# Softmax division on GpSimd and an even 96/96 key split in the attention of a streaming encoder

## The chip, the cores and the metric

The kernel runs on one core of a Trainium2 chip. The metric is the device time of the whole program in microseconds (us). Engines: TensorE (PE; its weight loads are shown apart as PEld), VectorE (DVE), ScalarE (ACT), GpSimd (POOL), SyncE (SP).

## The reference

A two-layer encoder step on 16 meta tokens, 512 new frames and 64 frames of a running stream, all in fp32. What matters here is the attention of each layer: 16 query heads in 2 groups of 8 share one key/value head each, in chunks of 64 frames that see their own chunk and the two before it.

```python
def sink_softmax(s, sink):
    m = jnp.maximum(jnp.max(s, axis=-1, keepdims=True), sink)
    e = jnp.exp(s - m)
    return e / (jnp.sum(e, axis=-1, keepdims=True) + jnp.exp(sink - m))
...
    s = jnp.einsum('nbqhgd,nbkhd->nbhgqk', qb, kb).astype(jnp.float32) * ATTN_SCALE
    s = jnp.where(valid[None, :, None, None, None, :], s, NEG_BIG)
    p = sink_softmax(s, sink)
    o = jnp.einsum('nbhgqk,nbkhd->nbqhgd', p.astype(v.dtype), vb)
```

The rest of a layer (a wide input projection, two convolution branches, gates, an output projection and a convolutional feed-forward) is matrix work with weights streamed from HBM, 174 panels per layer.

## The kernel before, in words

Every engine runs its own hand-written program; semaphores order them. The attention stage of a layer handles 10 chunks n = 0 to 9 (9 is the running stream) times 2 key heads v, 20 items in all. Chunks 0, 1 and 2 have 16, 80 and 144 keys, chunks 3 to 9 have 192. One item holds 8 query heads of 64 frames as four matrices of 128 rows.

The steps of an item (n, v), with the lines of the profile of before:

- POOL, `stage`: copies the item's queries into a zero-padded block, in two copies of 64 partitions (L410, L411), as soon as the scores of the item two places earlier are done.
- PE, `scores` (L555): four products of 128 query rows with the item's keys, into one of two pairs of PSUM banks.
- DVE, `maxima`: the row maxima (L1221) and two small operations on them (L1226, L1228).
- ACT, `exps` (L840, L843): the exponentials, written to SBUF with their sums; it waits until the transposes of the item two places earlier have read that buffer.
- DVE, `denominators`: adds the sink (L1243), takes the reciprocal (L1245), and multiplies all probabilities by it, one operation of 128 x (4 x keys) (L1248).
- PE, `turn` (L570, L572): transposes the four probability matrices into PSUM banks 4 and 5: keys 0 to 127 into bank 4, the rest into bank 5. It waits for the division and for the copies of the turn before, which used the same banks.
- ACT, `copy_first` (L854), copies bank 4 to SBUF, DVE, `copy_rest` (L1237), bank 5.
- PE, `values` (L588): multiplies the values with the transposed probabilities: four matmuls for the first block of keys, four for the second.
- ACT, `outputs_hi` (L862), and DVE, `outputs_lo` (L1256), split the result into two parts.

The items are pipelined by the order in which each engine's program is written. PE does, for chunk n: scores (n, 0), values (n-2, 1), turn (n-1, 0), scores (n, 1), values (n-1, 0), turn (n-1, 1). DVE's order, which matters below:

```python
            def attention(n):
                if has(n - 1):
                    denominators(n - 1, 0)
                if has(n):
                    maxima(n, 0)
                if has(n - 1):
                    copy_rest(n - 1, 0)
                    denominators(n - 1, 1)
                if has(n - 2):
                    outputs_lo(n - 2, 1)
                if has(n):
                    maxima(n, 1)
                if has(n - 1):
                    outputs_lo(n - 1, 0)
                    copy_rest(n - 1, 1)
```

So `copy_rest` of one item always stands right before `denominators` of the next. After the last chunk, `attention_end` fills PE's waits with parts of the next weight panel (L476). Before the stage, the values are transposed into tiles of 128 and 64 keys per chunk (`v_blocks`, L667, copied by DVE, L1212).

Of the kernel before, what the change touches and what calls it, by code (L numbers as in the profile page):

```python
# [25 lines left out]
ALU = mybir.AluOpType  # L26
# [4 lines left out]
DEPTH, D_MODEL, SEQ, N_META, DEC_SEQ, CHUNK, WINDOW, PAST = 2, 1024, 512, 16, 64, 64, 128, 128  # L31
HEAD_DIM, N_HEADS, N_KV, ROT, THETA = 64, 16, 2, 16, 500000.0
D_FF, SC_K, CF_K, FFN_K, EPS = 2816, 3, 31, 3, 1e-5
TP = N_META + SEQ
TOK = TP + DEC_SEQ
HALF = TOK // 2
KT = D_MODEL // 128
# [3 lines left out]
N_CHUNK = 1 + SEQ // CHUNK  # L41
# [32 lines left out]
CHUNKS = N_CHUNK + 1  # L74


O_KD, O_VV, O_QS, O_P, O_PT1, O_PT2 = 0, 1440, 3488, 4512, 6048, 7072
# [55 lines left out]
def chunk_span(c):  # L133

    if isinstance(c, int):
        if c == CHUNKS - 1:
            return TP, TP, WINDOW + DEC_SEQ
        if c == 0:
            return 0, 0, N_META
        if c < 3:  # L140
            return N_META + CHUNK * (c - 1), 0, N_META + CHUNK * c
    return c * CHUNK + (N_META - CHUNK), c * CHUNK + (N_META - 3 * CHUNK), 3 * CHUNK


def it2(l, n, v):

    return l * 16 + n * 2 + (v - 4)


def v_blocks(j):  # L150

    if j == 0:
        return [(0, 128)] + [(chunk_span(c)[1], 128) for c in range(3, N_CHUNK)]
    return [(chunk_span(c)[1] + 128, CHUNK) for c in range(3, N_CHUNK)] + [(TP, DEC_SEQ), (128, N_META)]


def has(c):
# [11 lines left out]
def encoder(nc, weights, xt, vecs, consts, kcache, vcache, cfhist, spill, y, kp, vp, scp, cfp, ffp, ks, vs):  # L169
# [12 lines left out]
    X = sb("x_q_merged", [128, KT, TOK])  # L182
# [9 lines left out]
    sums, rinv = sb("exp_sums", [128, N_KV, 4]), sb("inv_den", [128, N_KV, 4])  # L192
# [8 lines left out]
    PS = ctx.enter_context(nc.psum_tensor("ps", [128, 8, 512], F32))  # L201

    def view(off, n):
        return scr[:, off:off + n]
# [5 lines left out]
    VV = view(O_VV, 2048).rearrange("p (c j n) -> p c j n", c=8, j=2)  # L210
    ident, ones = con[:, CON["ident"]:CON["ident"] + 128], con[:, CON["ones"]:CON["ones"] + 128]
# [53 lines left out]
    kv_out = sem("kv_out")  # L265
# [11 lines left out]
    qrot = sem("qrot")  # L277
# [9 lines left out]
    qs_done = sem("qs_done")  # L287
    s_done = sem("s_done")
    nm_done = sem("nm_done")
    mx_done = sem("mx_done")  # L290
    es_done, p_done = sem("es_done"), sem("p_done")
    t_done = sem("t_done")
    pt1_done, pt2_done = sem("pt1_done"), sem("pt2_done")
    den_done, rinv_done = sem("den_done"), sem("rinv_done")
    pn_done, o_done = sem("pn_done"), sem("o_done")
# [52 lines left out]
    def _(pool):  # L348
        def plain():

            nc.gpsimd.sem_inc(carrier, 1)


        pool.dma_start(vs[:, 0:WINDOW - DEC_SEQ, :], vcache[:, DEC_SEQ:WINDOW, :]).then_inc(vs_out, 16)
        for l in range(DEPTH):

# [37 lines left out]
                if m < KT - 1:  # L394
                    partners(m % 2)

            def stage(c, n):

                q0 = chunk_span(c)[0]
                for v in range(N_KV):  # L400
                    if isinstance(c, int) and c == 0:
                        pool.wait_ge(qrot, l * KT + (4 * (v + 1) + 2))
                    pool.wait_ge(s_done, l * 20 + n * 2 + v + 1)
                    plain()
                    dst = view(O_QS + 512 * v, 512).rearrange("p (i n) -> p i n", i=4)
                    if isinstance(q0, int):
                        src = X[:, 4 * v:4 * v + 4, q0:q0 + 64]
                    else:
                        src = X[:, 4 * v:4 * v + 4, bass.ds(q0, 64)]
                    nc.gpsimd.tensor_copy(dst[0:64, :, 0:64], src[0:64, :, :])  # L410
                    nc.gpsimd.tensor_copy(dst[64:128, :, 64:128], src[64:128, :, :]).then_inc(qs_done, 1)  # L411

            for c in range(3):
                stage(c, c)
            with pool.Fori(3, N_CHUNK) as c:
                stage(c, c)
            stage(CHUNKS - 1, CHUNKS - 1)

            pool.wait_ge(krot, l * 2 + 2)
            pool.wait_ge(cache_in, l * 32 + 32)  # L420
# [6 lines left out]
                               KD[r, v, TP + DEC_SEQ:TP + DEC_SEQ + WINDOW]).then_inc(kv_out, 16)  # L427
            pool.wait_ge(d_out, d_ready(l, D_V + 1))
            plain()
            pool.dma_start(vp[bass.ds(l, 1), 0:64, :].rearrange("l p n -> (l p) n"), VV[64:128, 6, 0, :]).then_inc(kv_out, 16)  # L430
            pool.dma_start(vp[bass.ds(l, 1), 64:128, :].rearrange("l p n -> (l p) n"), VV[0:64, 6, 1, :]).then_inc(kv_out, 16)
            pool.dma_start(vs[bass.ds(l, 1), WINDOW - DEC_SEQ:WINDOW, :].rearrange("l p n -> (l p) n"),
                           VV[0:64, 7, 1, :]).then_inc(kv_out, 16)

# [29 lines left out]
    def _(pe):  # L464
# [94 lines left out]
        def turn(l, c, n, v):  # L559

            nk = chunk_span(c)[2]
            n1, n2 = min(nk, 128), max(nk - 128, 0)
            it = l * 20 + n * 2 + v
            pe.wait_ge(pn_done, it + 1)
            pe.wait_ge(pt1_done, it + 1)
            if n2:
                pe.wait_ge(pt2_done, it2(l, n, v) + 1)
            for i in range(4):
                P = view(O_P + 768 * v + 192 * i, 192)
                last = nc.tensor.transpose(PS[0:n1, 4, 128 * i:128 * i + 128], P[:, 0:n1], ident)  # L570
                if n2:
                    last = nc.tensor.transpose(PS[0:n2, 5, 128 * i:128 * i + 128], P[:, 128:nk], ident)  # L572
            last.then_inc(t_done, 1)

        def values(l, c, n, v):
            nk = chunk_span(c)[2]
            n1, n2 = min(nk, 128), max(nk - 128, 0)
            vt = v_tile(c)
            it = l * 20 + n * 2 + v
            pe.wait_ge(pt1_done, it + 2)  # L580
            if n2:
                pe.wait_ge(pt2_done, it2(l, n, v) + 2)
            pe.wait_ge(ol_done, it + 1)
            for j, (nn, o) in enumerate(((n1, O_PT1), (n2, O_PT2))):
                for r in range(2):
                    if nn:
                        probs = scr[0:nn, o + 512 * v:o + 512 * v + 512].rearrange("p (i r n) -> p i r n", i=2, r=2)[:, :, r, :]
                        last = nc.tensor.matmul(PS[64 * r:64 * r + 64, 6 + v, 0:256], VV[0:nn, vt, j, 64 * v:64 * v + 64], probs,  # L588
                                                start=(j == 0), stop=(j == (1 if n2 else 0)))
            last.then_inc(o_done, 1)  # L590
# [37 lines left out]
        for l in range(DEPTH):  # L628
# [34 lines left out]
            for j in range(2):  # L663
                pe.wait_ge(d_out, d_free(l, D_V + j))
                nc.tensor.sem_inc(carrier, 1)
                for b, (t0, n) in enumerate(v_blocks(j)):
                    last = nc.tensor.transpose(PS[0:n, 4 + 2 * ((D_V + j) % 2) + b // 4, 128 * (b % 4):128 * (b % 4) + 128],  # L667
                                               slot(O_QR, TOK, 0)[:, t0:t0 + n], ident)
# [63 lines left out]
    def _(act):  # L732
# [50 lines left out]
        for l in range(DEPTH):  # L783
# [63 lines left out]

            def copy_first(n, v):

                n1 = min(chunk_span(n)[2], 128)  # L850
                it = l * 20 + n * 2 + v
                act.wait_ge(t_done, it + 3)
                act.wait_ge(o_done, it + 1)
                nc.scalar.activation(scr[0:n1, O_PT1 + 512 * v:O_PT1 + 512 * v + 512], PS[0:n1, 4, :], ACT.Copy) \  # L854
                    .then_inc(pt1_done, 1)
# [136 lines left out]
    def _(dve):  # L992
        V = nc.vector
# [90 lines left out]
        for l in range(DEPTH):  # L1084
# [120 lines left out]
            def value_tiles():  # L1205

                for j in range(2):
                    dve.wait_ge(vt_ps, l * 2 + j + 1)
                    b0 = 4 + 2 * ((D_V + j) % 2)
                    groups = (((0, 0, 4, 128, 0), (1, 0, 3, 128, 4)), ((0, 0, 4, 64, 1), (1, 0, 3, 64, 5), (1, 3, 1, 16, 0)))[j]  # L1210
                    for b, c0, n, rows, v0 in groups:
                        last = V.tensor_copy(VV[0:rows, v0:v0 + n, j, :],  # L1212
                                             PS[0:rows, b0 + b, 128 * c0:128 * (c0 + n)].rearrange("p (t n) -> p t n", n=128))
                    last.then_inc(d_out, 1)
# [14 lines left out]

            def copy_rest(n, v):  # L1230

                n2 = max(chunk_span(n)[2] - 128, 0)
                it = l * 20 + n * 2 + v
                if n2:
                    dve.wait_ge(t_done, it + 3)
                    dve.wait_ge(o_done, it + 1)
                    V.tensor_copy(scr[0:n2, O_PT2 + 512 * v:O_PT2 + 512 * v + 512], PS[0:n2, 5, :]).then_inc(pt2_done, 1)  # L1237

            def denominators(n, v):
                nk = chunk_span(n)[2]  # L1240
                it = l * 20 + n * 2 + v
                dve.wait_ge(p_done, it + 3)
                V.tensor_tensor(sums[:, v, :], sums[:, v, :], es[:, v, :], ALU.add).then_inc(den_done, 1)  # L1243
                dve.wait_ge(den_done, it + 1)
                V.reciprocal(rinv[:, v, :], sums[:, v, :]).then_inc(rinv_done, 1)  # L1245
                dve.wait_ge(rinv_done, it + 3)
                probs = view(O_P + 768 * v, 768).rearrange("p (i n) -> p i n", i=4)[:, :, 0:nk]
                V.tensor_tensor(probs, probs, rinv[:, v, :].rearrange("p (i o) -> p i o", o=1).to_broadcast([128, 4, nk]),  # L1248
                                ALU.mult).then_inc(pn_done, 1)

            def outputs_lo(n, v):
                q0 = chunk_span(n)[0]
# [369 lines left out]
```

## Time and profile before

| | us |
|---|---|
| median of 3 runs | 2470.71 (2463.63 to 2472.2) |
| the profiled execution | 2472.28 |
| its span, first to last instruction | 2471.1 |
| PE busy | 2416.9 (98%) |
| DVE busy | 1654.5 (67%) |
| ACT busy | 862.2 (35%) |
| POOL busy | 110.1 (4%) |

Busy time is summed over the whole span; what a step costs has to be read in its stage. The attention stage lies near 200 to 281 us in the first layer and near 1423 to 1503 us in the second.

### The profile page before, as it was taken

The page shows a single profiled execution, that of the slowest core. Times are in us where ns is not written, and L with a number is a line of the kernel's source. Part 1 is how long each engine was busy: PE and PEld are TensorE (multiplying, and loading weights), DVE is VectorE, ACT ScalarE, POOL GpSimd, SP SyncE. Part 2 cuts the span into 40 slices and gives each one's busy share as a digit, 9 for nine tenths or more (in the row PEclk, how much of TensorE's full clock was granted, in tenths as well). Part 3 has the DMA queues.
Part 4 walks back from the last instruction along what each step waited for, and adds up shares of the span by engine and source line. Part 5 has one row for each costly group of instructions (what it writes and reads, how often), then busy time and mean ns, then how long its engine had stood idle before and what let it go on. Part 6 is the DMA issues. An engine that isn't in the chain of part 4 may idle for free.

```text
span 2471.1 us, 45704 instructions
## 1 busy us (share of the span) xinstructions
PE 2416.9 (98%) x17474; PEld 2365.5 (96%) x17474; DVE 1654.5 (67%) x2470; ACT 862.2 (35%) x1616; POOL 110.1 (4%) x199
## 2 busy tenths in 40 slices
PE   7999999999999999999999999999999999999997
PEld 6997899999999999999999968999999999999996
DVE  8888788876535663645788887888764357556366
ACT  4125532223523442423431264322244234334243
POOL 0022100000000000000000231000000000000000
PEclk9998999999999999999999989999999999999998
DMA  4220122222232222222232201222222322222223
GB/s 180 83 87 28 39 81 77 85 77 78 91 101 90 83 72 85 81 77 86 87 122 81 91 10 59 77 86 76 84 79 95 102 81 86 77 86 78 84 78 108
DMA packets 57368, 204.22 MB, mean 83 GB/s; under 512 B 8143, under 2 KB 8207, under 8 KB 57007
## 3 DMA queue, kind: packets, MB, share of 16 engines
q1 hardware_dynamic: 52560, 190.03, 23.2%
q0 software_dynamic: 4704, 12.79, 1.8%
q8 instruction: 68, 1.11, 0.2%
q14 instruction: 36, 0.29, 0.0%
HBM read 193.14 MB, written 8.50 MB: 82 GB/s over the span
## 4 chain that ended last, share of the span: by engine, by line
PE 94%; DVE 3%; ACT 1%; issue 1%; DMA 0%; DVEq 0%; POOL 0%; ACTq 0%; SPq 0%; POOLq 0%
PE ps L476 83%; PE ps L505 5%; PE ps L555 2%; PE ps L588 2%; PE ps L570 1%; DVE w_lo L996 1%; ACT w_hi L738 1%; PE ps L572 1%; PE ps L516 0%; DVE cf_acc L1046 0%; PE ps L667 0%; DVE xn_lo L1098 0%; DVE scratch L1010 0%; DVE x_q_merged L1480 0%; ACT xn_hi L788 0%
## 5 line engine op out<-in xcount | busy, mean ns | idle before, releaser
L476 PE MATMUL ps<-xn_hi,w_hi 128*128 128x296 f32 (+1 forms) x3584 | 779.8, 299 | 3.4 <-DVE w_lo L996 3.4
L738 ACT ACTIVATE w_hi<-raw 128x1024 fp32r<-128x1024 f32 x348 | 369.0, 1060 | 1182.8 <-PE ps L476 1116.0
L476 PE MATMUL ps<-xn_hi,w_lo 128*128 128x296 f32 (+1 forms) x3584 | 779.4, 299 | 0.0
L476 PE MATMUL ps<-xn_lo,w_hi 128*128 128x296 f32 (+1 forms) x3584 | 775.0, 298 | 0.0
L996 DVE TENSOR_TENSOR w_lo<-raw,w_hi 128x1024 fp32r<-128x1024 f32 x350 | 428.8, 1225 | 495.7 <-ACT w_hi L738 494.6
L476 PEld LDWEIGHTS ps<-xn_hi,w_hi 128*128 128x128 f32 x3584 | 583.8, 189 | 5.1 <-DVE w_lo L996 3.6
L476 PEld LDWEIGHTS ps<-xn_lo,w_hi 128*128 128x128 f32 x3584 | 583.5, 189 | 0.0
L476 PEld LDWEIGHTS ps<-xn_hi,w_lo 128*128 128x128 f32 x3584 | 580.2, 189 | 0.0
L476 PE MATMUL ps<-branch_hi,w_hi 128*128 128x296 f32 (+1 forms) x1296 | 282.7, 299 | 0.4
L476 PE MATMUL ps<-branch_hi,w_lo 128*128 128x296 f32 (+1 forms) x1296 | 281.7, 299 | 0.0
L1046 DVE SCALAR_TENSOR_TENSOR cf_acc<-glu,vec,cf_acc 128x622 f32<-128x622 f32 x352 | 280.0, 862 | 0.0
L476 PE MATMUL ps<-branch_lo,w_hi 128*128 128x296 f32 (+1 forms) x1296 | 279.9, 297 | 0.0
L476 PEld LDWEIGHTS ps<-branch_hi,w_hi 128*128 128x128 f32 x1296 | 211.1, 189 | 2.4 <-DVE w_lo L996 1.8
L476 PEld LDWEIGHTS ps<-branch_lo,w_hi 128*128 128x128 f32 x1296 | 210.7, 189 | 0.0
L476 PEld LDWEIGHTS ps<-branch_hi,w_lo 128*128 128x128 f32 x1296 | 209.7, 189 | 0.0
L1425 DVE SCALAR_TENSOR_TENSOR scratch<-scratch,vec 128x594 f32<-128x594 f32 x176 | 147.2, 837 | 37.6 <-ACT scratch L957 30.9
L1471 DVE TENSOR_TENSOR x_q_merged<-x_q_merged,ps 128x592 f32 (+1 forms) x48 | 36.7, 765 | 134.0 <-PE ps L476 123.2
L957 ACT ACTIVATE scratch<-scratch,vec 128x594 f32<-128x594 f32 x88 | 70.0, 795 | 161.1 <-DVE scratch L1448 97.0
L1032 DVE SCALAR_TENSOR_TENSOR cf_acc<-glu,vec,cf_acc (+1 forms) x128 | 110.9, 867 | 16.3 <-DVE cf_acc L1032 13.1
L555 PE MATMUL ps<-scratch 128*128 128x192 f32 (+3 forms) x320 | 63.1, 347 | 10.4 <-POOL scratch L411 5.9
L555 PEld LDWEIGHTS ps<-scratch 128*128 128x128 f32 x320 | 56.4, 226 | 12.4 <-POOL scratch L411 6.1
L505 PE MATMUL ps<-xn_hi,w_hi 128*128 128x296 f32 (+1 forms) x192 | 46.1, 323 | 15.7 <-DVE w_lo L996 11.3
(161 smaller groups left out, 2220.5 us busy)
## 6 DMA issues: line engine op xcount, KB each, us to landing
raw<-in_weights SPq DMA_DIRECT2D x350, 512.0 KB, 3.2
spill<-x_q_merged POOLq DMA_DIRECT2D x2, 2368.0 KB, 9.4
x_q_merged<-spill POOLq DMA_DIRECT2D x16, 296.0 KB, 3.1
x_q_merged<-in_xt SPq DMA_DIRECT2D x4, 592.0 KB, 8.1
out_y<-x_q_merged SPq DMA_DIRECT2D x8, 296.0 KB, 2.3
scratch<-scratch POOLq DMA_DIRECT2D x64, 18.5 KB, 2.7
con<-in_consts SPq DMA_DIRECT2D x1, 592.0 KB, 11.3
vec<-in_vecs SPq DMA_DIRECT2D x1, 576.0 KB, 5.6
```

The lines of the kernel that those rows point to most:

```text
L476: last = nc.tensor.matmul(out[:, h, :], a[:, s, wk], b[:, k, t0 + h * n:t0 + (h + 1) * n], start=(k == 0 and j == 0), stop=(k == nk - 1 an ...
L505: last = nc.tensor.matmul(outs[p][:, h, :], a[:, p, wk], b[:, k, t0 + h * n:t0 + (h + 1) * n], start=(k == 0 and j == 0), stop=(k == nk - ...
L555: last = nc.tensor.matmul(PS[:, 2 * v + i // 2, 256 * (i % 2):256 * (i % 2) + nk], view(O_QS + 512 * v + 128 * i, 128), keys, start=True, ...
L570: last = nc.tensor.transpose(PS[0:n1, 4, 128 * i:128 * i + 128], P[:, 0:n1], ident)
L588: last = nc.tensor.matmul(PS[64 * r:64 * r + 64, 6 + v, 0:256], VV[0:nn, vt, j, 64 * v:64 * v + 64], probs, start=(j == 0), stop=(j == (1 ...
L738: nc.scalar.activation(wh[:, s, :], raw[:, s, :], ACT.Copy).then_inc(hi_done, 1)
L957: nc.scalar.activation(dst, src[:, 0:S_OUT], ACT.Identity, bias=0.0, scale=col(l, "ffw", m * 3)) \
L996: return V.tensor_tensor(wl[:, s, :], raw[:, s, :], f(wh[:, s, :]), ALU.subtract).then_inc(lo_done, 1)
L1032: V.scalar_tensor_tensor(tile(acc, m), src, col(l, "cfw", m * CF_K + k), tile(acc, m), ALU.mult, ALU.add).then_inc(tap_glu, 1)
L1046: V.scalar_tensor_tensor(a, tile(G, 2 * g + t, k, CF_OUT), col(l, "cfw", k + (2 * g + t) * CF_K), a, ALU.mult, ALU.add).then_inc(tap_rest[ ...
L1425: V.scalar_tensor_tensor(dst, src[:, k:k + S_OUT], col(l, "ffw", m * 3 + k), dst, ALU.mult, ALU.add) \
L1471: V.tensor_tensor(halves(kept_tile(X, m, l)), halves(kept_tile(X, m, l)), d_tile(d0 + n + j, half(l)), ALU.add) \
```

## The change

The multiplication of the probabilities by their reciprocal sums moves from DVE (in `denominators`) to POOL (a new function `divide`). POOL's loop over chunks, before three unrolled chunks, a loop and a last one, is written out, and alternates the staging of an item two places ahead with the division of the present one. DVE waits for the previous division of the same buffer before it overwrites the reciprocals. The 192 keys of chunks 3 to 8 are split into 96 and 96 rows in place of 128 and 64, chunk 2's 144 into 96 and 48; chunk 9 keeps 128 and 64. The value tiles, their transposes and copies, and the two transfers that write the last values out follow that split.

```diff
+def key_split(c):
+
+    nk = chunk_span(c)[2]
+    n1 = WINDOW if isinstance(c, int) and c == CHUNKS - 1 else 96
+    return min(nk, n1), max(nk - n1, 0)
...
 def v_blocks(j):
 
     if j == 0:
-        return [(0, 128)] + [(chunk_span(c)[1], 128) for c in range(3, N_CHUNK)]
-    return [(chunk_span(c)[1] + 128, CHUNK) for c in range(3, N_CHUNK)] + [(TP, DEC_SEQ), (128, N_META)]
+        return [(0, 96)] + [(chunk_span(c)[1], 96) for c in range(3, N_CHUNK)]
+    return [(chunk_span(c)[1] + 96, 96) for c in range(3, N_CHUNK)] + [(TP, DEC_SEQ), (96, 48)]
...
+        nc.gpsimd.sem_inc(pn_done, 2)
...
-            def stage(c, n):
-
-                q0 = chunk_span(c)[0]
+            def stage(n, v):
+
+                q0 = chunk_span(n)[0]
+                if n == 0:
+                    pool.wait_ge(qrot, l * KT + (4 * (v + 1) + 2))
+                pool.wait_ge(s_done, l * 20 + n * 2 + v + 1)
+                if n:
+                    pool.wait_ge(pn_done, l * 20 + n * 2 + v)
+                plain()
+                dst = view(O_QS + 512 * v, 512).rearrange("p (i n) -> p i n", i=4)
+                src = X[:, 4 * v:4 * v + 4, q0:q0 + 64]
+                nc.gpsimd.tensor_copy(dst[0:64, :, 0:64], src[0:64, :, :])
+                nc.gpsimd.tensor_copy(dst[64:128, :, 64:128], src[64:128, :, :]).then_inc(qs_done, 1)
+
+            def divide(n, v):
+
+                nk = chunk_span(n)[2]
+                pool.wait_ge(rinv_done, l * 20 + n * 2 + v + 3)
+                pool.wait_ge(p_done, l * 20 + n * 2 + v + 3)
+                pool.wait_ge(qs_done, l * 20 + min(n * 2 + v + 3, 20))
+                plain()
+                probs = view(O_P + 768 * v, 768).rearrange("p (i n) -> p i n", i=4)[:, :, 0:nk]
+                nc.gpsimd.tensor_tensor(probs, probs, rinv[:, v, :].rearrange("p (i o) -> p i o", o=1)
+                                        .to_broadcast([128, 4, nk]), ALU.mult).then_inc(pn_done, 1)
+
+            for v in range(N_KV):
+                stage(0, v)
+            for n in range(CHUNKS):
                 for v in range(N_KV):
...
+                    if n + 1 < CHUNKS:
+                        stage(n + 1, v)
+                    divide(n, v)
...
-            pool.dma_start(vp[bass.ds(l, 1), 0:64, :].rearrange("l p n -> (l p) n"), VV[64:128, 6, 0, :]).then_inc(kv_out, 16)
-            pool.dma_start(vp[bass.ds(l, 1), 64:128, :].rearrange("l p n -> (l p) n"), VV[0:64, 6, 1, :]).then_inc(kv_out, 16)
+            pool.dma_start(vp[bass.ds(l, 1), 0:32, :].rearrange("l p n -> (l p) n"), VV[64:96, 6, 0, :]).then_inc(kv_out, 16)
+            pool.dma_start(vp[bass.ds(l, 1), 32:128, :].rearrange("l p n -> (l p) n"), VV[0:96, 6, 1, :]).then_inc(kv_out, 16)
...
         def turn(l, c, n, v):
 
             nk = chunk_span(c)[2]
-            n1, n2 = min(nk, 128), max(nk - 128, 0)
+            n1, n2 = key_split(c)
             it = l * 20 + n * 2 + v
-            pe.wait_ge(pn_done, it + 1)
+            pe.wait_ge(pn_done, it + 3)
...
-                    groups = (((0, 0, 4, 128, 0), (1, 0, 3, 128, 4)), ((0, 0, 4, 64, 1), (1, 0, 3, 64, 5), (1, 3, 1, 16, 0)))[j]
+                    groups = (((0, 0, 4, 96, 0), (1, 0, 3, 96, 4)), ((0, 0, 4, 96, 1), (1, 0, 2, 96, 5), (1, 2, 1, 64, 7), (1, 3, 1, 48, 0)))[j]
...
             def denominators(n, v):
-                nk = chunk_span(n)[2]
                 it = l * 20 + n * 2 + v
                 dve.wait_ge(p_done, it + 3)
                 V.tensor_tensor(sums[:, v, :], sums[:, v, :], es[:, v, :], ALU.add).then_inc(den_done, 1)
                 dve.wait_ge(den_done, it + 1)
+                dve.wait_ge(pn_done, it + 1)
                 V.reciprocal(rinv[:, v, :], sums[:, v, :]).then_inc(rinv_done, 1)
-                dve.wait_ge(rinv_done, it + 3)
-                probs = view(O_P + 768 * v, 768).rearrange("p (i n) -> p i n", i=4)[:, :, 0:nk]
-                V.tensor_tensor(probs, probs, rinv[:, v, :].rearrange("p (i o) -> p i o", o=1).to_broadcast([128, 4, nk]),
-                                ALU.mult).then_inc(pn_done, 1)
```

The functions `values`, `copy_first` and `copy_rest` take their two row counts from `key_split` as well.

## Rows read from the trace of the kernel before

**Rows 1.** The page: the span, and busy time, share and instructions of each engine.

```profile
span 2471.1 us, 45704 instructions
...
PE 2416.9 (98%) x17474; PEld 2365.5 (96%) x17474; DVE 1654.5 (67%) x2470; ACT 862.2 (35%) x1616; POOL 110.1 (4%) x199
```

**Rows 2.** Attention by stretches: length, busy PE, PEld, DVE, ACT, POOL; clock, DMA share, GB/s.

```profile
201.60:222.10 20.50, 18.72 (x81) 14.48 (x81) 11.10 (x35) 9.14 (x51) 5.10 (x13) 0.50 0.09 26
222.10:270.00 47.90, 47.90 (x329) 34.10 (x328) 45.36 (x110) 37.23 (x155) 19.80 (x33) 1.00 0.05 10
...
1444.10:1492.00 47.90, 47.90 (x330) 34.11 (x328) 45.46 (x111) 37.19 (x154) 20.18 (x34) 1.00 0.05 10
```

**Rows 3.** The chain of waits through attention, first layer: start, us, engine, line.

```profile
217.96 1.01 PE ps L570 x4
...
221.94 0.66 PE ps L570 x4
...
224.48 0.26 PE ps L570
...
228.99 1.30 PE ps L555 x8
...
269.93 0.26 PE ps L570
...
273.31 0.33 PE ps L570
...
277.21 0.26 PE ps L570
```

**Rows 4.** Timeline of PE's weight loads, one item: start, us, idle before.

```profile
238.36 0.14 PEld L570 LDWEIGHTS ps<-con,scratch 128*128 128x128 f32 x1 [0.38 <-DVE scratch L1248]
...
241.27 0.19 PEld L588 LDWEIGHTS ps<-scratch 64*64 64x64 f32 x4 [0.38 <-issue]
241.85 0.14 PEld L570 LDWEIGHTS ps<-con,scratch 128*128 128x128 f32 x1 [0.39 <-DVE scratch L1248]
```

**Rows 5.** Timeline of DVE in the same item.

```profile
239.50 0.68 DVE L1237 COPY scratch<-ps 64x512 f32<-64x512 f32 x1
240.10 0.14 DVE L1243 TENSOR_TENSOR exp_sums<-exp_sums,sink_exp 128x4 f32<-128x4 f32 x1
240.28 0.18 DVE L1245 RECIPROCAL inv_den<-exp_sums 128x4 f32<-128x4 f32 x1
240.49 0.96 DVE L1248 TENSOR_TENSOR scratch<-scratch,inv_den 128x768 f32<-128x768 f32 x1
```

**Rows 6.** Timeline of all engines at the stage's start.

```profile
199.31 0.78 DVE L1183 TENSOR_TENSOR x_q_merged<-x_q_merged,scratch 128x592 f32<-128x592 f32 x1
...
200.27 1.20 POOL L410 COPY scratch<-x_q_merged 64x256 f32<-64x256 f32 x1 [7.21 <-DVE x_q_merged L1183]
...
201.52 0.40 POOL L411 COPY scratch<-x_q_merged 64x256 f32<-64x256 f32 x1
201.58 0.35 DVE L1228 TENSOR_TENSOR sink_diff<-neg_max,neg_sink 128x4 f32<-128x4 f32 x1
...
201.97 0.40 PE L555 MATMUL ps<-scratch 128*128 128x16 f32 x1 [2.88 <-POOL scratch L411]
```

**Rows 7.** POOL's groups by line and shape, whole span: busy us, mean ns of one.

```profile
L410 POOL COPY scratch<-x_q_merged 64x256 f32 x24 | 16.8, 699 | 56.7 <-PE ps L555 56.7
...
L411 POOL COPY scratch<-x_q_merged 64x256 f32 x24 | 9.6, 401 | 1.0
...
L370 POOL MEMSET scratch<- 128x1024 f32 x2 | 2.3, 1145 | 0.0
...
L1593 POOL MEMSET const-float32-0.0<- 128x1 f32 x1 | 0.1, 99 | 0.4 <-issue 0.4
```

**Rows 8.** Two stretches by themselves: columns as in rows 2.

```profile
198.00:201.60 3.60, 1.06 (x8) 0.97 (x8) 3.46 (x7) 2.40 (x3) 1.28 (x2) 1.00 0.00 0
270.00:273.40 3.40, 2.27 (x17) 1.19 (x17) 3.12 (x8) 2.70 (x12) 0.00 (x0) 1.00 0.07 12
```

More of the change, by code:

```diff
@@ L395, in _ @@
                     partners(m % 2)
-            def stage(c, n):
-                q0 = chunk_span(c)[0]
-                for v in range(N_KV):
[L401 to L417, printed above, removed]
+            def stage(n, v):
[10 more added lines that the diff above has]
+                nc.gpsimd.tensor_copy(dst[64:128, :, 64:128], src[64:128, :, :]).then_inc(qs_done, 1)
@@ L571, in turn @@
                 if n2:
-                    last = nc.tensor.transpose(PS[0:n2, 5, 128 * i:128 * i + 128], P[:, 128:nk], ident)
+                    last = nc.tensor.transpose(PS[0:n2, 5, 128 * i:128 * i + 128], P[:, n1:nk], ident)
             last.then_inc(t_done, 1)
         def values(l, c, n, v):
-            nk = chunk_span(c)[2]
-            n1, n2 = min(nk, 128), max(nk - 128, 0)
+            n1, n2 = key_split(c)
             vt = v_tile(c)
@@ L848, in copy_first @@
             def copy_first(n, v):
-                n1 = min(chunk_span(n)[2], 128)
+                n1 = key_split(n)[0]
                 it = l * 20 + n * 2 + v
@@ L1230, in copy_rest @@
             def copy_rest(n, v):
-                n2 = max(chunk_span(n)[2] - 128, 0)
+                n2 = key_split(n)[1]
                 it = l * 20 + n * 2 + v
```

## The prediction

> **What bounds the kernel now.** I read the page first: the span is 2471.1 us, TensorE (PE) is busy 98% of it, VectorE (DVE) 67% and GpSimd (POOL) 4% [rows 1]. On a share alone, work moved from DVE to POOL looks free and useless at once. But the change lies wholly in the attention stage, so its price is read there. The stage has two halves by clock [rows 2]: from 201.60 to 222.10 us the granted clock is 0.50 (1.2 GHz) and the first, short chunks run; from 222.10 to 270.00 it is 1.00 (2.4 GHz), PE is busy 47.90 of 47.90 us, DVE 45.36, POOL 19.80. The second layer repeats this (47.90 and 45.46). So PE is full and DVE nearly so; which of them sets the pace?
>
> The chain of waits answers it [rows 3]. Call one pass over a chunk and a key head an item; PE does scores, values of an older item, then the eight transposes ("turn") of the item in between. From the first transpose at 224.48 to the one at 269.93 lie 13 items, 45.45/13 = 3.50 us each, and every piece of the chain is PE's: scores (1.30), values and transposes. DVE is in no link of it. The weight loads do show an idle time of 0.38 and 0.39 us "until L1248", the division [rows 4]: that is tempting, but PE itself was streaming the values then, so a faster division there buys nothing.
>
> **The loop that lies just under it.** Before a turn can start, the previous turn's result must be copied out of its two PSUM banks, and DVE does that copy (L1237) in program order right ahead of this item's denominators and division. So there is a loop from turn to turn through DVE: the turn starts at 238.36 [rows 4]; the copy starts at 239.50, the add of the sums at 240.10, the reciprocal at 240.28, ended at 240.46 [rows 5]. That is 2.10 us. Then the division, 240.49 to 241.45 [rows 5], and the next turn at 241.85 [rows 4]. The loop takes about 3.14 us with 0.05 us to wake PE, and PE's own work 3.50: the loop has about 0.36 us to spare. The change puts a slower engine into exactly this loop.
>
> **The change part by part.** *Division on POOL.* DVE's 0.96 us leaves the loop; in its place stand a semaphore to POOL, the multiplication there, and a semaphore to PE. The first handover: DVE's L1183 ends at 199.31 + 0.78 = 200.09 and POOL starts at 200.27, 0.18 us. The second: POOL's L411 ends at 201.52 + 0.40 = 201.92 and PE loads at 201.97, 0.05 us [rows 6]. So the new loop is 2.10 + 0.18 + 0.05 = 2.33 us plus the multiplication D.
>
> D has no row: POOL runs no operation with two inputs here. Lower end: the same operation on DVE, 0.96 us [rows 5]. Upper end: POOL's undisturbed copy takes 0.401 us for 256 elements [rows 7]; three times that for 768 elements and twice for two inputs is 2.41 us. Nearer prices take a fixed part of 0.099 us off (the one-element memset): the copy then costs (0.401 - 0.099)/256 = 1.18 ns an element, the memset of 1024 (1.145 - 0.099)/1023 = 1.02 ns [rows 7]. If two inputs need two passes of that, D = 0.10 + 768 x 2.36 ns = 1.91 or 0.10 + 768 x 2.04 ns = 1.67 us. I take the middle, 1.8 us.
>
> The Trainium skill speaks against this part: GPSIMD Engine Reference, section on elementwise cycle accounting, advises VectorE for two-input elementwise work and gives 4497 ns on GpSimd for 2048 fp32 elements. No run here shows it; an estimate from it is 4497 x 768/2048 = 1.69 us, and with that the sum below would come out 3 us lower.
>
> The loop is then 2.33 + 1.8 = 4.13 us, longer than PE's 3.50, and PE waits 0.63 us an item. Per layer: 12 intervals between turns with 192 keys, 12 x 0.63 = 7.6 us. The interval 224.48 to 227.97 (144 keys, 576 elements, D = 0.10 + 576 x 2.2 ns = 1.37, loop 3.70) grows by 0.2. The last two, 269.93 to 273.31 to 277.21, were 3.38 and 3.90 [rows 3] and become 4.13 each: 0.75 and 0.23. Together 8.8 us, in two layers 17.6 us. In the first chunks, at half clock, turns follow each other at 3.98 us (217.96 to 221.94, [rows 3]), their divisions have 64 to 320 elements and there is no second block to copy: nothing.
>
> *What is queued behind it on POOL.* The staging of the next query block for an item two later now stands between two divisions: two copies of 0.401 us, with 0.18 us to start about 1.0 us. It begins when the division ends, as the turn does (0.05 + about 0.9 us until scores follow), so scores start at most 0.1 to 0.2 us late, inside the 0.63 us that PE has to wait anyway. POOL's sum per item is 1.0 + 0.2 + 1.8 = 3.0 us, below 4.13. The mean of 0.699 us for the first copy [rows 7] I read as copies held up beside DVE's operations with two inputs, the division above all; that cause leaves. The reverse appears: DVE's L1228 takes 0.35 us instead of 0.16 and ends at 201.93, just when POOL's copy ends [rows 6], so DVE's small operations with two inputs will be held until a division ends. They belong to maxima of later items, and the copy on the loop starts 1.14 us after the turn; the loop's own add comes 1.74 us after it, when POOL's staging is done. I cost it at nothing; without that cover it would be up to 1.8 us an item. POOL's output transfers after the last chunk start a few us later; they are awaited only eight weight pairs later.
>
> *DVE relief.* 0.96 us an item comes off an engine that is not on the chain: nothing.
>
> *96 and 96 keys.* Transposes cost by the moving columns (128 either way): nothing. In values, the second four matmuls run from 241.27 to 241.85, 0.58 us [rows 4]. One matmul of 192 columns takes 1.30/8 = 0.163 us [rows 3], so 256 take 0.217; the four go in two pairs on two column halves, 0.433 us. The rest, 0.147 us, is spent around the switch from 128-row to 64-row form. With 96 rows twice that switch can go: 0.147 us x 6 chunks x 2 heads x 2 layers = 3.5 us at most. But it comes off PE's 3.50 us, which no longer sets the pace: nothing is collected. *Value tiles:* one more small copy per layer (about 0.3 us), with the first turn more than 1 us away: nothing.
>
> The profiled execution took 2472.28 us (span 2471.1); 2472.28 + 17.6 = 2489.9, and from the median of 2470.71 the same 17.6 gives 2488.3. I say 2488.
>
> **The rivals.** *Not slower: the division stays under PE.* It decides where D falls to 1.2 us (loop 3.50), and in full at 0.96: loop 3.29, PE's item 3.35, and the time is 2470.7 - 3.5 = 2467. For it: POOL's memset handles 1024 elements in 1.145 us, so one pass over 768 is below 1 us. Against: two inputs. A change under 0.5% (12.4 us, about what a measurement of this kernel can tell from no change) needs D under about 1.63.
>
> *Dearer division.* At D = 2.41 the loop is 4.74: 12 x 1.24 + 0.6 + 1.4 + 0.8 = 17.7 us per layer, 2506. For it: a broadcast operand and an engine whose copy already runs at 1.56 ns an element with its fixed part.
>
> *The clock falls.* PE now idles 0.8 of each 4.13 us. The clock fell at 201.6 after a stretch in which PE was busy 1.06 of 3.60 us; in 270.00 to 273.40, busy 2.27 of 3.40, it stayed at 1.00 [rows 8]. The new items, 3.35 of 4.13 us busy, look like the second. If it fell for one stretch of 20.5 us per layer, as at 201.60, half of each would be lost: 20 us on top, 2508.
>
> **How the numbers follow.** The loop with D from 1.63 to 2.4: 0.60. Dearer still: 0.05. The clock: 0.05. These are slower by over 0.5%: 0.70. D under 1.63, or a loop with more slack than I read, within 0.5%: 0.27. Faster by over 0.5% would need 12.4 us where only 3.5 are to be had: 0.03. The range goes from just under the median (short D, values' saving partly collected), 2470, to the dear division or one clock fall, 2508.
>
> **What would show it.** Turn to turn at about 4.1 us in place of 3.50, with PE's wait before the first transpose released by POOL; POOL's multiplication near 1.8 us; DVE busy well below 45 of 48 us; values in about 1.0 us; staging copies at 0.40 us. I am wrong if turns still follow at 3.5 us or less (D short), or if the clock in the stage is below 1.00.

## The result and the profile after

The changed kernel takes 2477.44 us (median of 8 runs, 2476.8 to 2481.23), the kernel before 2469.69 (8 runs, 2461.25 to 2472.2): a ratio of 1.0042 with a 95% interval of 1.0031 to 1.0054. By the ratio that is slower by about 10.4 us (0.0042 x 2469.69; the two medians lie 7.75 us apart), where 17.6 were forecast; the time lies in the range of 2470 to 2508. By the prediction's own bound of 0.5% it counts as no measurable change, although the interval leaves no doubt of the sign.

The page after, span and busy time as in [rows 1]:

```profile
span 2475.8 us, 45731 instructions
...
PE 2410.8 (97%) x17474; PEld 2361.2 (95%) x17474; DVE 1629.5 (66%) x2432; ACT 860.8 (35%) x1616; POOL 149.6 (6%) x239
```

The same two stretches as in [rows 2] (length, then busy PE, PEld, DVE, ACT, POOL, the clock, the DMA share and GB/s):

```profile
201.60:222.10 20.50, 19.09 (x86) 15.00 (x86) 9.16 (x33) 9.63 (x52) 5.65 (x14) 0.52 0.08 26
222.10:270.00 47.90, 45.10 (x305) 32.30 (x304) 33.77 (x90) 34.13 (x143) 28.35 (x39) 1.00 0.00 1
```

At the full clock PE is no longer busy throughout (45.10 of 47.90), DVE fell from 45.36 to 33.77, and POOL rose from 19.80 to 28.35. No engine is full: a sign that the pace is set by a loop through several of them.

PE's weight loads (start, length, what was loaded, and in brackets the idle time before and what ended it): the first row is the turn of (2, 0), the next four are one whole item and the start of the next, the last is the turn of (9, 1).

```profile
223.80 0.12 PEld L589 LDWEIGHTS ps<-con,scratch 128*96 128x96 f32 x1 [0.56 <-POOL scratch L427]
...
242.69 0.12 PEld L589 LDWEIGHTS ps<-con,scratch 128*96 128x96 f32 x1 [0.70 <-POOL scratch L427]
...
243.68 1.27 PEld L574 LDWEIGHTS ps<-scratch 128*128 128x128 f32 x8 [0.16 <-POOL scratch L417]
245.17 0.63 PEld L606 LDWEIGHTS ps<-scratch 96*64 96x64 f32 x8 [0.23 <-issue]
246.50 0.12 PEld L589 LDWEIGHTS ps<-con,scratch 128*96 128x96 f32 x1 [0.70 <-POOL scratch L427]
...
280.83 0.14 PEld L589 LDWEIGHTS ps<-con,scratch 128*128 128x128 f32 x1 [0.39 <-POOL scratch L427]
```

From turn to turn it is now 246.50 - 242.69 = 3.81 us. The values are one form of eight loads, where [rows 4] had a switch between two. The same two turns, (2, 0) and (9, 1), in the kernel before:

```profile
224.41 0.14 PEld L570 LDWEIGHTS ps<-con,scratch 128*128 128x128 f32 x1 [0.39 <-issue]
...
277.14 0.14 PEld L570 LDWEIGHTS ps<-con,scratch 128*128 128x128 f32 x1 [0.38 <-issue]
```

From the turn of (2, 0) to that of (9, 1) the 15 intervals take 280.83 - 223.80 = 57.03 us, against 277.14 - 224.41 = 52.73 before: 4.30 us more per layer. In the second layer it is 1503.07 - 1446.04 = 57.03 against 1499.42 - 1446.70 = 52.72. Two layers: 8.6 us, most of the 10.4. The text below calls these "the 15 intervals" of a kernel.

DVE in the same item, to be laid beside [rows 5]:

```profile
243.81 0.69 DVE L1255 COPY scratch<-ps 96x512 f32<-96x512 f32 x1 [0.23 <-PE ps L591]
244.42 0.15 DVE L1260 TENSOR_TENSOR exp_sums<-exp_sums,sink_exp 128x4 f32<-128x4 f32 x1
244.60 0.18 DVE L1263 RECIPROCAL inv_den<-exp_sums 128x4 f32<-128x4 f32 x1
```

and POOL, with the division in place of DVE's L1248:

```profile
244.99 1.46 POOL L427 TENSOR_TENSOR scratch<-scratch,inv_den 128x768 f32<-128x768 f32 x1 [1.36 <-DVE inv_den L1263]
246.61 0.39 POOL L416 COPY scratch<-x_q_merged 64x256 f32<-64x256 f32 x1 [0.16 <-issue]
247.04 0.40 POOL L417 COPY scratch<-x_q_merged 64x256 f32<-64x256 f32 x1
```

Here the loop can be read off link by link: turn at 242.69, copy at 243.81, add at 244.42, reciprocal from 244.60 to 244.78, 0.21 us to POOL, division from 244.99 to 246.45, 0.05 us to PE, turn at 246.50. That is 2.35 us and the division's 1.46.

POOL's groups by shape (busy us, mean ns of one):

```profile
L427 POOL TENSOR_TENSOR scratch<-scratch,inv_den 128x768 f32<-128x768 f32 x28 | 41.0, 1465 | 42.4 <-DVE inv_den L1263 42.4
L416 POOL COPY scratch<-x_q_merged 64x256 f32<-64x256 f32 x40 | 17.7, 443 | 25.8 <-DVE x_q_merged L1201 13.6 <-ACT scratch L838 6.8 <-issue 5.1
L417 POOL COPY scratch<-x_q_merged 64x256 f32<-64x256 f32 x40 | 16.9, 423 | 1.6
...
L427 POOL TENSOR_TENSOR scratch<-scratch,inv_den 128x576 f32<-128x576 f32 x4 | 4.6, 1144 | 6.9 <-DVE inv_den L1263 6.9
```

From 576 to 768 elements the division grows from 1144 to 1465 ns: 1.67 ns an element and 0.18 us fixed.

For the totals, the clock has to be watched as well. The stretch at half clock at the start of the attention stage does not always last as long: in the profile of before it takes 20.5 us in both layers, in that of the changed kernel 20.5 us in the first and 6.8 us in the second. Runs are therefore best compared at the same mean granted clock. At 0.986 to 0.987 the changed kernel took 2481.15 and 2481.23 us, the kernel before 2470.2 to 2472.7 in the runs of all batches: some 10 us, as the ratio says.

### The profile page after: what moved, and what is told of

Same layout as the page of the kernel before. It is cut to its first block and busy times, and to the rows that moved or that the text cites. A ratio compares the mean times of both kernels' runs of the same rounds, so it can differ in the third digit from the quotient of the medians.

```text
span 2475.8 us, 45731 instructions
## 1 busy us (share of the span) xinstructions
PE 2410.8 (97%) x17474; PEld 2361.2 (95%) x17474; DVE 1629.5 (66%) x2432; ACT 860.8 (35%) x1616; POOL 149.6 (6%) x239
```

## The experiments

My theory: the loop turn, copy, denominators, division on POOL, turn sets the pace. Rivals: the 96/96 form or PE itself costs the time; POOL and DVE hold each other up; the clock takes it. Ratios are to the kernel before on the same chip, in brackets the 95% interval.

**E1, the split alone.** The kernel before with `key_split` and all that follows from it; POOL's loop and `denominators` stay as they were. Against the kernel before:

```diff
-            n1, n2 = min(nk, 128), max(nk - 128, 0)
+            n1, n2 = key_split(c)
...
-                n2 = max(chunk_span(n)[2] - 128, 0)
+                n2 = key_split(n)[1]
```

> The split into 96 and 96 keys alone; the division stays on DVE. Loop theory: PE sets the pace, the eight matmuls of values run in one form, and turns follow every 3.35 us in chunks 3 to 8 in place of 3.50; DVE, at 3.3 us an item, may hold it at 3.4. That is 2 to 3.5 us less than before, ratio 0.9986 to 0.9992. Rival (the split itself costs, by its row counts or its extra copies): turns at 3.5 us or more and a time equal to before or up to 5 us above.

Measured: 2466.7 us, 1.0013 [1.0001, 1.0025]. A miss. Turns come in pairs, 3.32 and 3.91 us around 235 us, and the 15 intervals take 270.05 - 216.79 = 53.26 us, more than before. The window, DVE and POOL of E1:

```profile
222.10:270.00 47.90, 44.85 (x320) 33.65 (x318) 44.44 (x105) 34.52 (x142) 18.12 (x29) 1.00 0.06 11
```

```profile
236.67 1.19 DVE L1254 TENSOR_TENSOR scratch<-scratch,inv_den 128x768 f32<-128x768 f32 x1
237.78 0.94 DVE L1227 TENSOR_REDUCE score_max<-ps 128x4 f32<-128x768 f32 x1
238.76 0.16 DVE L1232 SCALAR_TENSOR_TENSOR neg_max<-score_max,neg_sink 128x4 f32<-128x4 f32 x1
238.96 0.16 DVE L1234 TENSOR_TENSOR sink_diff<-neg_max,neg_sink 128x4 f32<-128x4 f32 x1
239.04 0.69 DVE L1243 COPY scratch<-ps 96x512 f32<-96x512 f32 x1
239.64 0.15 DVE L1249 TENSOR_TENSOR exp_sums<-exp_sums,sink_exp 128x4 f32<-128x4 f32 x1
239.83 0.18 DVE L1251 RECIPROCAL inv_den<-exp_sums 128x4 f32<-128x4 f32 x1
240.04 0.96 DVE L1254 TENSOR_TENSOR scratch<-scratch,inv_den 128x768 f32<-128x768 f32 x1
```

```profile
236.65 0.39 POOL L417 COPY scratch<-x_q_merged 64x256 f32 x1 [2.20 <-PE ps L562]
237.09 1.03 POOL L418 COPY scratch<-x_q_merged 64x256 f32 x1
```

PE now has idle time (44.85 of 47.90). DVE has none to give: from one division to the one after, each operation starts at most 0.04 us after the end of the one before it, and often earlier. Two items take 3.32 + 3.91 = 7.23 us. In the kernel before, DVE's operations follow each other as closely (0.03 and 0.04 us in [rows 5]), over 7.0 us for two items. So DVE was as full there as PE, and shortening PE's item alone gives nothing. The time that E1 loses on top comes from a division that starts just behind a staging copy: it takes 1.19 us in place of 0.96, 0.23 us more in every second item, and the next copy takes 1.03 in place of 0.40. The two engines hold each other. The Trainium skill says as much (SBUF — State Buffer, section "Who interferes with whom": a VectorE instruction with two SBUF inputs contends with a GpSimd instruction that reads SBUF); these rows agree.

**E2, the division on POOL alone**, keys split 128 and 64 as before (`key_split` and what follows from it undone).

```diff
-            n1, n2 = key_split(c)
...
+            n1, n2 = min(nk, 128), max(nk - 128, 0)
```

> The division on POOL alone; keys split 128 and 64 as before. Loop theory: turns follow every 3.81 us as in the changed kernel, since PE's own 3.50 us lies below the loop; time within 1 us of the changed kernel, ratio to before 1.003 to 1.005. Rival (the split is what costs): turns at 3.5 us and a ratio of 1.000. Second rival (PE's work adds to POOL's): turns at 3.95 us, ratio 1.006.

Measured: 2480.29 us, 1.0063 [1.0048, 1.0078], somewhat above the expected ratio; all its runs were at 0.987 to 0.988. The turns, in PE's weight loads of E2:

```profile
237.34 0.14 PEld L583 LDWEIGHTS ps<-con,scratch 128*128 128x128 f32 x1 [0.56 <-POOL scratch L420]
...
241.16 0.14 PEld L583 LDWEIGHTS ps<-con,scratch 128*128 128x128 f32 x1 [0.56 <-POOL scratch L420]
```

3.82 us, as after (3.81): within the loop the split is worth nothing, and PE's wait is shorter by 0.14 us (0.56 against 0.70), just because PE works that much longer. The 15 intervals take 279.40 - 222.23 = 57.17 us, as after, so the loss belongs to the division on POOL.

**E3, the loop cut by order.** The change, with DVE's `denominators` of an item put ahead of `copy_rest` of the item before; same operations, same engines.

```diff
             def attention(n):
-                if has(n - 1):
-                    denominators(n - 1, 0)
+                if isinstance(n, int) and n == 1:
+                    denominators(0, 0)
                 if has(n):
                     maxima(n, 0)
                 if has(n - 1):
-                    copy_rest(n - 1, 0)
                     denominators(n - 1, 1)
+                    copy_rest(n - 1, 0)
...
+                if has(n) and not (isinstance(n, int) and n == 0):
+                    denominators(n, 0)
+                if has(n - 1):
                     copy_rest(n - 1, 1)
```

> The changed kernel with DVE's order altered: the denominators of an item ahead of the copy of the turn before. Loop theory: that takes the copy and the wait for the turn out of the way of the division, so POOL can divide while PE still turns the item before; PE's own work sets the pace again, turns every 3.35 to 3.45 us, and the time is 2 to 4 us below before (ratio 0.998 to 0.9995), some 10 us below the changed kernel. Rival (POOL is the bound by its order of division and staging, or by the port that it shares with DVE): turns stay near 3.8 us and the ratio near 1.004.

Measured: 2467.86 us, 1.0011 [1.0000, 1.0021]. DVE and PE's weight loads of E3:

```profile
237.94 0.15 DVE L1260 TENSOR_TENSOR exp_sums<-exp_sums,sink_exp 128x4 f32<-128x4 f32 x1
238.12 0.18 DVE L1263 RECIPROCAL inv_den<-exp_sums 128x4 f32<-128x4 f32 x1
238.63 0.69 DVE L1255 COPY scratch<-ps 96x512 f32<-96x512 f32 x1 [0.33 <-PE ps L591]
```

```profile
237.43 0.12 PEld L589 LDWEIGHTS ps<-con,scratch 128*96 128x96 f32 x1 [0.39 <-POOL scratch L427]
...
240.75 0.12 PEld L589 LDWEIGHTS ps<-con,scratch 128*96 128x96 f32 x1 [0.38 <-issue]
```

The reciprocal is done before the copy starts, and turns follow at 3.32 to 3.39 us: the loop was the cause. The 15 intervals take 274.38 - 223.65 = 50.73 us, 2.0 less than before. The total didn't fall below that of before, as I had expected: 8 of its 12 runs were at a mean clock of 0.987, of before's 29 only three at 0.987 or lower. The two profiled executions, both with a half-clock stretch of 20.5 us in each layer, give 2468.74 against 2472.28: 3.5 us less. Before's profile has one more such stretch elsewhere (3.4 us from 1259.8), so part of the 3.5 can be that.

**E4, the division halved**: DVE divides two of the four matrices, POOL the other two.

```diff
-                probs = view(O_P + 768 * v, 768).rearrange("p (i n) -> p i n", i=4)[:, :, 0:nk]
+                probs = view(O_P + 768 * v, 768).rearrange("p (i n) -> p i n", i=4)[:, 2:4, 0:nk]
...
+                V.tensor_tensor(probs, probs, rinv[:, v, 0:2].rearrange("p (i o) -> p i o", o=1).to_broadcast([128, 2, nk]),
+                                ALU.mult).then_inc(pd_done, 1)
```

> The changed kernel with the division shared: DVE divides two of the four matrices right after its reciprocal, POOL the other two. Loop theory with both engines at once: POOL's share takes 0.18 + 384 x 1.67 ns = 0.82 us, the loop 2.10 + 0.21 + 0.82 + 0.05 = 3.18, so PE's 3.35 to 3.45 us sets the pace and the time is at or up to 4 us below before. Rival (operations with two inputs on DVE and POOL exclude each other): the halves follow one another, 2.10 + 0.5 + 0.2 + 0.82 + 0.05 = 3.7 us, ratio 1.003.

Measured: 2467.41 us, 1.0014 [1.0002, 1.0026], turns at 3.43 and 3.49 us. DVE's and POOL's half in E4:

```profile
237.40 0.56 DVE L1269 TENSOR_TENSOR scratch<-scratch,inv_den 128x384 f32<-128x384 f32 x1
```

```profile
237.57 1.07 POOL L428 TENSOR_TENSOR scratch<-scratch,inv_den 128x384 f32<-128x384 f32 x1 [1.37 <-DVE inv_den L1265]
```

By the fit above POOL's half would take 0.18 + 384 x 1.67 ns = 0.82 us alone (an estimate); it takes 1.07 beside DVE's half, 0.25 us more. The halves don't run one behind the other in full, which the rival's 3.7 us needed, but the loop of the expectation, with 1.07 in place of 0.82, is 2.10 + 0.21 + 1.07 + 0.05 = 3.43 us. That is one of the two measured distances, so POOL's half still sets the pace there, and the time didn't fall below before's.

**E5, split and order, division on DVE**: E3's order in E1.

> Split 96 and 96 and DVE's altered order, with the division still on DVE. The split alone left DVE without idle time, at 7.23 us for two items. Theory (DVE's own work is the bound there): the order does not shorten it, turns come at 3.5 to 3.6 us on average, ratio 1.000 to 1.002. Rival (the order is what gained in the reordered kernel, wherever the division runs): turns at 3.35 us on average as there.

Measured: 2481.61 us, 1.0052 [1.0033, 1.0071]; turns alternate between 3.33 and 4.19 us. Neither expectation was right. DVE and PE's weight loads of E5:

```profile
241.92 0.96 DVE L1254 TENSOR_TENSOR scratch<-scratch,inv_den 128x768 f32<-128x768 f32 x1
242.80 0.68 DVE L1243 COPY scratch<-ps 96x512 f32<-96x512 f32 x1
```

```profile
243.55 0.66 PEld L594 LDWEIGHTS ps<-scratch 96*64 96x64 f32 x8 [1.07 <-issue]
```

The copy now stands behind DVE's own division and ends at 242.80 + 0.68 = 243.48; the values, which need it, start at 243.55, with PE's weight loads idle for 1.07 us before them. So E3's order pays only because the division is off DVE.

**E6, a second multiplication** on POOL, by ones (it changes no value).

```diff
+                pool.wait_ge(pd_done, l * 20 + n * 2 + v + 1)
+                plain()
+                nc.gpsimd.tensor_tensor(probs, probs, ones[:, 0:4].rearrange("p (i o) -> p i o", o=1)
                                         .to_broadcast([128, 4, nk]), ALU.mult).then_inc(pn_done, 1)
```

> The changed kernel with a second multiplication on POOL, by ones, behind the division. Loop theory: the loop grows by the whole second operation and its semaphore, 3.81 + 1.46 + 0.1 to 0.2 = 5.4 to 5.5 us from turn to turn with 192 keys, some 25 us more per layer, 2525 to 2535 us. Rival (part of POOL's time is hidden, or DVE's operations held at the shared port add to it): turns below 5.2 or above 5.7 us.

Measured, one run: 2534.53 us. POOL and a turn in E6:

```profile
240.82 1.47 POOL L428 TENSOR_TENSOR scratch<-scratch,inv_den 128x768 f32<-128x768 f32 x1 [1.37 <-DVE inv_den L1268]
242.46 1.47 POOL L432 TENSOR_TENSOR scratch<-scratch,con 128x768 f32<-128x768 f32 x1 [0.18 <-POOL scratch L428]
```

```profile
243.98 0.12 PEld L594 LDWEIGHTS ps<-con,scratch 128*96 128x96 f32 x1 [2.35 <-POOL scratch L432]
...
249.44 0.12 PEld L594 LDWEIGHTS ps<-con,scratch 128*96 128x96 f32 x1 [2.35 <-POOL scratch L432]
```

5.46 us a turn: 3.81 and 242.46 - 240.82 = 1.64. What POOL takes longer, the item takes longer, one for one. PE sat idle for 2.35 us of each item here, and the granted clock fell to 0.50 for stretches of 3.4 us within the loop (from 232.5, 249.5 and 266.6 us in the first layer); those turns came at 6.2 to 6.3 us. So the total's place within the expected 2525 to 2535 us is in part the clock's doing; the 5.46 us of a turn are not.

**E7, the order with keys at 128 and 64** (E3 with E2's split).

> Division on POOL and the altered order, keys split 128 and 64. Theory: PE's own work is the bound and is 0.147 us an item longer without the even split: turns at 3.50 us, 1.8 us per layer more than the reordered kernel with 96 and 96, ratio to before 1.000 to 1.002. Rival (the split does nothing to PE's pace): turns at 3.35 us here too.

Measured: 2470.31 us, 1.0016 [1.0006, 1.0026]. Turns in E7's weight loads:

```profile
236.19 0.14 PEld L583 LDWEIGHTS ps<-con,scratch 128*128 128x128 f32 x1 [0.38 <-issue]
...
239.68 0.14 PEld L583 LDWEIGHTS ps<-con,scratch 128*128 128x128 f32 x1 [0.38 <-issue]
```

3.49 us, PE's own item as before; with 96 and 96 keys 3.32 to 3.39. The split is worth 0.10 to 0.17 us an item, the 0.147 of the forecast, and is collected where PE sets the pace. E7 is also the counterpart of E1: DVE is relieved of the division and PE's item is as long as before, and the 15 intervals take 274.51 - 222.24 = 52.27 us against 52.73. Shortening DVE alone gives hardly anything either.

**E8, E3 once more**, beside E7.

> The reordered kernel (division on POOL, 96 and 96) once more, for its time at equal mean clock. Theory: turns at 3.35 us again; runs with the same mean granted clock as runs of the kernel before lie 2 to 4 us below them, and the ratio of all runs depends on how often the half clock at the start of the stage lasts long. Rival (the reordered kernel loses elsewhere what the turns gain): at equal clock the times are the same.

Measured: 2468.49 us, 1.0001 [0.9990, 1.0013]; the 15 intervals take 272.77 - 222.06 = 50.71 us. At a mean clock of 0.987 its runs took 2467.5 to 2469.7 us, those of before (over all batches) 2470.2 to 2472.7. At 0.988, however, its two runs took 2466.0 and 2467.8 us, and those of before on the same chip 2465.2 to 2469.7. The shorter turns are there, but the totals don't settle between the two expectations.

**E9 to E12, the stage's start kept busy.** To take the clock out of the comparison, three further matmuls of 512 columns, whose result is never read, stand behind the first scores, where PE otherwise waits (2.88 us in [rows 6]). E9 adds them to the kernel before, E10 to the change, E11 to E3.

```diff
+            if isinstance(n, int) and n == 0:
+                pe.wait_ge(d_out, d_free(l, D_V))
+                nc.tensor.sem_inc(carrier, 1)
+                for _ in range(3):
+                    nc.tensor.matmul(PS[:, 4, :], ident, con[:, 0:512], start=True, stop=True)
```

> The kernel before, with three matmuls of no use (512 columns, 0.85 us each at full clock, result unused) in PE's idle 2.9 us after the stage's first scores. In the runs so far the clock fell there, for 20.5 or for 6.8 us, in every kernel and differently from one execution to the next; that blurs comparisons of a few us. Theory: with PE busy the clock stays, the mean clock is 0.992 or more in every execution, and the time is 5 to 10 us below the kernel before. Rival (the clock falls in the next idle time anyway, while PE waits for the first exponentials): no change in time or spread.

> The changed kernel with the same three matmuls. Loop theory: turns at 3.81 us; the difference to the same form of the kernel before is what the loop costs, 8 to 10 us in two layers. Rival (half of the measured loss came from the clock): 4 to 5 us.

> The reordered kernel with the same three matmuls. Theory: turns at 3.35 us; 2 to 4 us below the same form of the kernel before. Rival (the reordered kernel loses elsewhere what its turns gain): no difference between the two.

Measured: E9 2455.25 us, 0.9957 [0.9941, 0.9973]; E10 2471.4, 1.0020 [1.0008, 1.0031]; E11 2458.17, 0.9968 [0.9955, 0.9982]. By its median E9 is 11 us below the kernel before on its chip, a little more than expected. The stage's start in E9, to lay beside [rows 8] and the first of [rows 2]:

```profile
198.00:201.60 3.60, 3.40 (x16) 1.82 (x14) 2.43 (x5) 1.00 (x2) 2.39 (x4) 1.00 0.21 33
201.60:222.10 20.50, 18.70 (x136) 13.57 (x134) 18.54 (x55) 16.48 (x83) 6.43 (x15) 1.00 0.06 21
```

The clock stays at 1.00, and 136 matmuls run in the stretch where 81 did. E10 over E9 is 16 us, more than the 8 to 10 I had expected. The loop's part is as expected: the 15 intervals of the first layer, at full clock in both, take 278.32 - 221.28 = 57.04 us against E9's 52.72, 4.3 us a layer. Two things were added. In its profile the clock fell all the same, for 10.2 us from 208.2 and for 3.4 us from 1495.0. The only E10 run at E9's mean clock of 0.996 took 2463.48 us, 8 us above E9's median. And at the full clock the staging behind a division is late in the short chunks too, which I had costed at nothing; scores (1, 1) of E10, on PE:

```profile
208.03 1.86 PE L574 MATMUL ps<-scratch 128*128 128x80 f32 x8 [0.34 <-POOL scratch L417]
```

The same scores in E9, at 206.06, don't wait. In the second layer, where both are at full clock, the turns from (0, 0) to (2, 0) take 1441.62 - 1431.37 = 10.25 us in E10 and 1429.60 - 1419.98 = 9.62 in E9. E11 has the short turns (15 intervals 266.10 - 215.39 = 50.71 us, against E9's 267.85 - 215.13 = 52.72) but was expected 2 to 4 us below E9 and isn't. The late staging is left in it (first layer, (0, 0) to (2, 0): 10.26 us), and in the second layer of its profile the clock fell for 6.8 us from 1420.2.

**E12, staging first**: E11, with POOL staging both query blocks of the next chunk ahead of the two divisions.

```diff
+                if n + 1 < CHUNKS:
+                    for v in range(N_KV):
+                        stage(n + 1, v)
                 for v in range(N_KV):
-                    if n + 1 < CHUNKS:
-                        stage(n + 1, v)
                     divide(n, v)
```

The two waits that tie staging and division to each other follow that order.

> The reordered kernel with the three matmuls, and with POOL staging both query blocks of the next chunk before it divides the two of the present one. Theory of a second cost: in the first chunks POOL's staging waits behind divisions, PE idles there (14.65 us for the first five intervals between turns in place of 13.7 in the kernel before with the same matmuls), and the clock falls more often. With staging first these intervals come back to 13.7 us, the mean clock to 0.995, turns stay at 3.35 us, and the time is some 4 us below the kernel before with the same matmuls: about 2451 us, ratio to the plain kernel before 0.993 to 0.995. Rival (the order of staging does not matter, the first chunks are slow for another reason): intervals at 14.6 us, mean clock 0.991 to 0.995, about 2458 us.

Measured: 2455.64 us, 0.9956 [0.9939, 0.9972]; the 15 intervals take 268.10 - 217.76 = 50.34 us. That is 2.4 us a layer under E9, yet the total is E9's and not the 2451 us expected. The order of staging matters: in the second layer, at full clock, the turns from (0, 0) to (2, 0) take 1431.48 - 1421.61 = 9.87 us, against 10.26 in E11 and 9.62 in E9, so a part of the delay is left. In the first layer of its profile the clock fell, for 6.8 us from 205.4, and its runs were at 0.992 to 0.995, all of E9's at 0.995 or 0.996. So E9 and E12 both beat the kernel before by about 0.44%. In E9 the useless matmuls are the only difference; E12 was not run without them, but E11, whose division and order are those of E3 and E8, has a ratio of 0.9968 with them where those two have 1.0011 and 1.0001. The moved division with a good order neither adds to the total nor takes from it anything that these runs can tell.

## Why the prediction was right, and where its size was off

*The loop.* Right. I named turn, `copy_rest`, denominators, division, turn, at 2.33 us and D; it measured 2.35 and 1.46, E2 shows it without the split, E3 breaks it by order alone, and E6 lengthens it one for one. The chances leaned too far, though: slower by over 0.5% had 0.70, and it came out 0.42% slower, a result within 0.5%, which had 0.27 on the condition of D under 1.63 or of more slack in the loop. The first of these came true.

*D.* This is the term that was mis-sized: 1.8 us forecast, 1.465 measured. It was the middle of two estimates, 1.67 and 1.91, and both lay too high. They took a fixed part of 0.099 us from the one-element memset of [rows 7] and 2.04 to 2.36 ns an element for two inputs; the division's fixed part is 0.18 us and its elements cost 1.67 ns. One reading is that only the fixed part was wrong: if the copy has 0.18 us as well, it costs (0.401 - 0.18)/256 = 0.86 ns an element, and twice that is 1.73. The copy ran with one length alone, so that is not shown. With D = 1.465 the sum of the prediction gives a loop of 2.33 + 1.465 = 3.80 us, 12 x 0.30 = 3.6 for the long chunks, and with the other intervals a good 4 us a layer; 4.30 were measured. The Trainium skill's figure for a two-input operation (GPSIMD Engine Reference, section on elementwise cycle accounting), scaled to 768 elements an estimate of 1.69 us, was too high as well; the run's 1.465 decides.

*The single intervals.* 144 keys: forecast 3.70, measured 227.45 - 223.80 = 3.64, but not by the loop that was named. The division takes 1.144 us there and not 1.37, so the loop is 2.33 + 1.14 = 3.47, under PE's own 3.49. What lengthens the interval is the staging, for which the scores wait, and no wait of PE for POOL covers that here; that the number fits is luck. PE's weight loads and POOL of the changed kernel:

```profile
224.79 1.27 PEld L574 LDWEIGHTS ps<-scratch 128*128 128x128 f32 x8 [0.18 <-POOL scratch L417]
...
227.45 0.12 PEld L589 LDWEIGHTS ps<-con,scratch 128*96 128x96 f32 x1 [0.39 <-POOL scratch L427]
```

```profile
226.10 1.14 POOL L427 TENSOR_TENSOR scratch<-scratch,inv_den 128x576 f32<-128x576 f32 x1 [1.36 <-DVE inv_den L1263]
```

The division ends at 227.24, 0.21 us before the turn, where it is 0.05 us in the long chunks. The last interval, (9, 0) to (9, 1), was to grow from 3.90 to 4.13 and is 280.83 - 277.01 = 3.82; by the same weight loads it was 277.14 - 273.31 = 3.83 before.

*Staging on POOL* starts 0.16 us behind the division and makes scores 0.16 us late, in the long chunks inside PE's wait: as forecast. DVE's small operations were held by 0.04 us at most in the item shown. At full clock (E10) the first chunks aren't free: (0, 0) to (2, 0) takes 0.6 us more than in E9. At half clock the difference between after and before was 0.1 us (first layer, 223.80 - 209.38 = 14.42 against 224.41 - 210.09 = 14.32).

*DVE's relief worth nothing.* True of this change, but the reason given, that DVE is in no link of the chain, was incomplete: E1 shows DVE equally full. PE's shorter item is collected only together with a shorter DVE (E3; alone, E1 and E7 gain little or nothing). The 45.36 of 47.90 us that DVE is busy in [rows 2] had said as much, and I read it as "nearly".

*The clock* was a rival at 0.05. It didn't fall inside the changed kernel's long chunks in its profile, but in E6 it did, and in E10 once at their end (3.4 us from 1495.0). Left open: why the stage's start falls to half clock for a longer time in one profile than in another, and whether it does so more often when POOL divides. I argue that the moment at which PE's idle time comes decides; no run tells that apart.

## What to carry to other kernels

Before moving work to an idle but slower engine, write down the loop that the work is part of, semaphores included, and compare its length with the busiest engine's time per item; an idle share of 96% says nothing on that. If the loop is too long, look at the program order on the engines in it first: exchanging two steps on DVE took 6.3 us off the 15 intervals of a layer, where the division on POOL had added 4.3, though the total only came back to that of before. And when two engines are both full in a stage, shorten both or neither.

## What the hardware showed beyond that

A POOL multiplication of two fp32 inputs took 0.18 us and 1.67 ns an element per partition (1465 ns for 768, 1144 for 576). Beside a staging copy on POOL, DVE's division took 1.19 us in place of 0.96 and the next copy 1.03 in place of 0.40. Eight value matmuls in one 96-row form saved 0.10 to 0.17 us against two forms of 128 and 64 rows. Three useless matmuls in PE's wait at the stage's start kept the granted clock at 1.00 there in E9's profile and brought 0.43% of the whole program, about as much as the division on POOL had cost; in the profiles of E10, E11 and E12, with the same matmuls, it fell in at least one layer all the same.
